# Expert outputs of a mixture-of-experts layer scattered to their final rows

## Chip, cores and metric

The kernel runs on one core of a Trainium2 chip. The metric is the device time of one execution in microseconds (us), the median of several runs.

## What is computed

One step of a streaming encoder for 384 tokens (256 of a prompt, 8 x 16 of running streams) of 1024 numbers each: attention, then a mixture of experts. The change lies in the second half:

```python
idx, wts = route(h, w_router, e_bias)      # 8 of 64 experts for each token
y = (silu(h @ ws1) * (h @ ws3)) @ ws2      # shared expert
for e in range(64):                        # rows of h that chose e
    hid = silu(h[rows_e] @ w1[e]) * (h[rows_e] @ w3[e])
    y[rows_e] += (hid @ w2[e]) * wts_e
out = layer_norm(ALPHA * x + gate * y) * ln2_g + ln2_b
```

An expert's weights are 3 MB (w1, w3 and w2, 1 MB each). There are 384 x 8 = 3072 choices.

## The kernel before

The stages follow one another with a barrier of all engines between: conditioning, projections, attention of the prompt and of the streams, output projection, routing, experts, combine. Choices are kept in blocks of 64 slots. Each of the 64 experts has one block; an expert with more than 64 tokens has extra blocks, for which NBLK = 64 + 47 numbers are reserved. With the inputs used 23 extra blocks are in use, so 87 blocks of 64 slots hold the 3072 choices.

**Routing** (L1217 on) scores, picks eight experts a token, ranks each choice within its expert and so gives it a block and a slot; `t.rows` holds that for each token and choice. Eight matmuls a tile of tokens turn one-hot slots (`SL`) and one-hot blocks times the token's number (`CB`) into `t.tokens`, slot by block, the token that sits there. An empty slot holds token 0. SP meanwhile loads the weights of experts 0 to 3.

**Experts** runs over 64 blocks. Weights have WB = 4 buffers, and so have the gathered rows XG. For expert n PE does the first matmuls of n+1 (L1561), turns the hidden numbers of n (L1602), turns the gathered rows of n+2 (L1551) and multiplies n by w2 (L1610), 64 rows in two halves of 512 columns, which stand on partitions 0 to 63 and 64 to 127 of `Y`. Then it runs the extra blocks of n (`extra`, a loop whose bounds are read from `t.ov`): first matmuls L1575, the turning of the *next* extra block's gathered rows (L1566, `XGo`), hidden numbers L1583, second matmuls L1588. DVE copies the result to `Y` (L1684) or `Yo` (L1673), ACT and DVE do what lies between. SP waits for the copy, stores both halves to `t.y_dram` (L1502; extra blocks L1497) and then asks for the weights of n+4. POOL issues the gathers from `t.h_dram`, each with a copy of 64 indices ahead (L1517 and L1520; extra blocks L1525 and L1528).

The order of POOL's work is written out by hand:

```python
def body(it, i, last):
    extra(pool, at(it, i), gather_next)
    if not last:
        pool.wait_ge(xt_mm, at(it, i, 1))
        gather(at(it, i, WB), i, at(it, i, WB + 1))
```

**Combine** takes the tokens in three tiles of 128. POOL gathers the eight rows of each token with indirect DMAs (L1727) by `t.rows` into eight buffers, two tiles ahead. DVE adds three of the eight with their weights (L1770), PE the other five through diagonal matrices (L1755); then DVE adds, scales, normalises (L1773 to L64), POOL gives the root (L80) and scales tiles 0 and 1 (L1717, L1719), SP stores.

The blocks 64 to 110 of `t.y_dram` are filled with zeros by SP during the attention of the prompt (L632).

## Time and profile before

| | |
|---|---|
| time, median of 3 runs | 1443.95 us (1440.63 to 1446.89) |
| the profiled execution, first to last instruction (span) | 1441.5 us |
| PE busy | 1142.5 us, 79% |
| DVE busy | 467.1 us, 32% |
| POOL busy | 174.2 us, 12% |
| moved by DMA | 382.58 MB, mean 265 GB/s |
| weights of the experts (L1208 to L1210) | 192 DMAs of 1024 KB |

The profile gives for the profiled execution the span and no other time of it; the span lies 2.5 us below the median of the runs and within their range. PE is TensorE, PEld its weight loads, DVE VectorE, ACT ScalarE, POOL GpSimd, SP SyncE, which issues most of the DMAs. A busy share is a mean over stages that are bound by different things, so the stages are read one by one below.

### The profile page before, as it was taken

Reading aid. Unit: us, or ns where it says so; the run is one execution under the profiler, and the core shown is the slowest. Engines: PE = TensorE matmul, PEld = TensorE weight load, DVE = VectorE, ACT = ScalarE, POOL = GpSimd, SP = SyncE. Lnnn points to the kernel's source line nnn. Section 1 sums busy time; section 2 is a strip of 40 time slices with the busy share of each in tenths; the row PEclk is TensorE's granted clock in tenths of the full one; section 3 lists DMA queues with packets and bytes.
Section 4 is the critical chain, followed back from the end, with each engine's and each line's share of the span. In section 5 each row is a group of like instructions: output and inputs, shape, how many; then the busy total and the mean of one; then the engine's idle time right before and its main releaser. Section 6 shows DMA issues by size and latency. Waiting matters only on the chain. (4 is left out here: it accounts for less than half of the span.)

```text
span 1441.5 us, 23491 instructions
## 1 busy us (share of the span) xinstructions
PE 1142.5 (79%) x7919; PEld 741.4 (51%) x7920; DVE 467.1 (32%) x873; ACT 249.1 (17%) x502; POOL 174.2 (12%) x284
## 2 busy tenths in 40 slices
PE   3299999996685799586888887999867698778763
PEld 2197787784564344343555544555544454444421
DVE  4324323337843114774222221222211121111246
ACT  1122212325454000101111111111111011011000
POOL 0001211100000000002120111101110110110055
PEclk9999999996789799787999999999999899898987
DMA  8575786438363861193469899998799999999774
GB/s 290 122 269 193 252 272 216 156 132 295 111 201 108 299 189 69 57 415 103 153 199 376 332 345 387 376 391 294 267 368 372 371 381 379 384 382 380 321 257 151
DMA packets 120488, 382.58 MB, mean 265 GB/s; under 512 B 14501, under 2 KB 31845, under 8 KB 95726
## 3 DMA queue, kind: packets, MB, share of 16 engines
q1 hardware_dynamic: 105742, 338.12, 64.9%
q0 software_dynamic: 12960, 40.53, 9.1%
q10 hardware_dynamic: 1728, 3.15, 0.6%
q8 instruction: 38, 0.62, 0.2%
q14 instruction: 20, 0.16, 0.0%
HBM read 335.37 MB, written 46.37 MB: 265 GB/s over the span
## 5 line engine op out<-in xcount | busy, mean ns | idle before, releaser
L1561 PE MATMUL PS<-W,XT 128*64 128x256 f32 x2048 | 263.0, 413 | 85.5 <-DMA W<-w 83.0
L1561 PEld LDWEIGHTS PS<-W,XT 128*64 128x64 f32 x2048 | 179.6, 149 | 191.9 <-issue 137.9
L1610 PE MATMUL PS<-W,hidT 128*64 128x512 f32 x512 | 124.0, 605 | 2.8 <-DVE hidT L1679 2.0
L1679 DVE COPY hidT<-PS 128x128 f32<-128x128 f32 x64 | 18.7, 292 | 311.6 <-PE PS L1602 310.8
L425 DVE TENSOR_TENSOR w_lo<-raw,w_hi 128x2048 fp32r<-128x2048 f32 x26 | 59.5, 2289 | 148.4 <-ACT w_hi L387 148.4
L1632 ACT ACTIVATE sg<-PS 64x256 f32<-64x256 f32 x64 | 24.2, 378 | 445.3 <-PE PS L1561 445.3
L358 PE MATMUL PS<-w_hi,u_hi 128*128 128x512 f32 x240 | 95.6, 398 | 0.0
L358 PE MATMUL PS<-w_hi,u_lo 128*128 128x512 f32 x240 | 94.8, 395 | 0.0
L358 PE MATMUL PS<-w_lo,u_hi 128*128 128x512 f32 x240 | 94.7, 395 | 0.0
L1575 PE MATMUL PS<-W,XTo 128*64 128x256 f32 x736 | 84.5, 381 | 7.3 <-DVE Yo L1673 6.7
L1575 PEld LDWEIGHTS PS<-W,XTo 128*64 128x64 f32 x736 | 60.4, 137 | 39.8 <-issue 25.5
L1684 DVE COPY Y<-PS 128x512 f32<-128x512 f32 x64 | 44.3, 692 | 95.8 <-PE PS L1610 95.8
L387 ACT CAST w_hi<-raw 128x2048 fp32r<-128x2048 f32 x26 | 49.5, 1903 | 139.9 <-DMA raw<-w_in 108.2
L1520 POOL DMA_INDIRECT XG<-h_rows,ix x64 | 59.2, 925 | 50.6 <-POOL ix L1517 50.6
L1610 PEld LDWEIGHTS PS<-W,hidT 128*64 128x64 f32 x512 | 31.2, 136 | 44.6 <-issue 39.0
L1517 POOL COPY ix<-tokens 64x1 int32 (+1 forms) x64 | 11.6, 181 | 333.1 <-PE PS L1551 268.6
L1588 PE MATMUL PS<-W,hidTo 128*64 128x512 f32 x184 | 44.6, 605 | 8.8 <-DVE hidTo L1670 8.8
L358 PEld LDWEIGHTS PS<-w_hi,u_hi 128*128 128x128 f32 x240 | 45.1, 188 | 12.2 <-issue 1.0
L1114 PE MATMUL PS<-Wa,oaT 128*128 128x512 f32 x96 | 45.3, 628 | 7.0 <-DMA Wa<-p_a 7.0
L358 PEld LDWEIGHTS PS<-w_hi,u_lo 128*128 128x128 f32 x240 | 45.1, 188 | 10.8
L358 PEld LDWEIGHTS PS<-w_lo,u_hi 128*128 128x128 f32 x240 | 45.1, 188 | 10.5
L1551 PE MATMUL PS<-ident,XG 64*128 64x64 f32 x512 | 43.0, 225 | 6.9 <-DMA XG<-h_rows,ix 6.9
(314 smaller groups left out, 1470.6 us busy)
## 6 DMA issues: line engine op xcount, KB each, us to landing
W<-w SPq DMA_DIRECT2D x192, 1024.0 KB, 12.5
raw<-w_in SPq DMA_DIRECT2D x26, 1024.0 KB, 9.1
expert_rows<-Y SPq DMA_DIRECT2D x128, 128.0 KB, 9.1
oaT<-w_ada SPq DMA_DIRECT2D x8, 1536.0 KB, 7.7
expert_rows<-zeros SPq DMA_DIRECT2D x23, 512.0 KB, 6.7
expert_rows<-Yo SPq DMA_DIRECT2D x46, 128.0 KB, 2.9
obT<-w_ada SPq DMA_DIRECT2D x8, 512.0 KB, 8.1
kc<-cache_k_diff SPq DMA_DIRECT2D x8, 512.0 KB, 4.6
```

Of the source, the lines that this page charges most:

```text
L358: mm = pe.matmul(PS[:, n % 5], u, w, start=start, stop=stop)
L387: act.copy(w_hi[:, i % 2].rearrange("p k n -> p (k n)"), t.raw[:, i % 2].rearrange("p k n -> p (k n)")).then_inc(hi_done, 1)
L425: dve.tensor_tensor(w_lo[:, i % 2], t.raw[:, i % 2], w_hi[:, i % 2].bitcast(F32), ALU.subtract).then_inc(lo_done, 1)
L1114: pe.matmul(PS[:, 2 * (m % 2)], t.oaT[:, k, q], Wa[:, c, k], start=k == 0, stop=k == KD - 1)
L1520: pool.indirect_dma_start(XG[:, i], None, t.h_dram, bass.IndirectOffsetOnAxis(ap=ix[:, i:i + 1], axis=0)).then_inc(g_in[i], 16)
L1551: mm = pe.transpose(PS[:, 0, SLOTS * k:SLOTS * k + SLOTS], XG[:, i, P * k:P * k + P], t.ident[0:SLOTS, 0:SLOTS])
L1561: mm = pe.matmul(PS[64 * h:64 * h + 64, 2 + i % 2, 0:F], XT[:, i % 2, k], t.W13[:, i, h, k], start=k == 0, stop=k == KD - 1)
L1575: mm = pe.matmul(PS[64 * h:64 * h + 64, 7, 0:F], XTo[:, k], t.W13[:, i, h, k], start=k == 0, stop=k == KD - 1)
L1588: mm = pe.matmul(PS[64 * h:64 * h + 64, 7], hidTo[:, j], t.W2[:, i, j, CW * h:CW * h + CW], start=j == 0, stop=j == 1)
L1610: mm = pe.matmul(PS[64 * h:64 * h + 64, 5 + i % 2], hidT[:, i % 2, j], t.W2[:, i, j, CW * h:CW * h + CW], start=j == 0, stop=j == 1)
L1632: act.activation(sg[:, i % 2], PS[0:SLOTS, 2 + i % 2, 0:F], ACT.Silu).then_inc(silu_done, 1)
L1684: dve.tensor_copy(Y[:, i % 2], PS[:, 5 + i % 2]).then_inc(yy_ev, 1)
```

## The change

`t.y_dram` gets another layout: 8 x 384 rows of 1024 numbers, by choice and token, as half rows of 512. Routing computes a second list: beside the token of each slot (plus one, so that zero means empty) the choice number times 384, with both in one matmul of 222 columns, once for each 64 partitions. From them come `t.tokens` with a number beyond the last token in empty slots (save in the first four blocks and the first extra one, where it is token 0) and `t.places`, the half row to which each slot's result goes, or a number beyond the end. Gathers and scatters have a bound on the index and skip what lies beyond. In experts POOL writes each result by an indirect DMA of 128 half rows (`scatter`, `scatter_extra`); SP only loads weights, behind PE's last matmul of the expert. POOL writes one block of 64 half rows ahead of all. In combine SP loads 24 plain blocks of 128 rows, each into a buffer of its own. The zero fill goes. `wait_ge` counts follow. The core of it:

```diff
-            sp.wait_ge(t.zeros_done, 1)
-            fills = range(E * SLOTS, NBLK * SLOTS, P)
-            for n in fills:
-                r = min(P, NBLK * SLOTS - n)
-                sp.dma_start(t.y_dram[n:n + r].rearrange("r (a d) -> r a d", a=4),
-                             t.zeros[0:r, :].unsqueeze(1).to_broadcast([r, 4, D // 4])).then_inc(rows_zero, 16)
-            sp.wait_ge(rows_zero, 16 * len(fills))
...
                 for k in range(TOPK):
-                    mm = pe.matmul(PS[0:SLOTS, 5, 0:NBLK], SL[:, n % 2, k], CB[:, n % 2, k], start=n + k == 0, stop=n == NT - 1 and k == TOPK - 1)
+                    for h in range(2):
+                        mm = pe.matmul(PS[SLOTS * h:SLOTS * h + SLOTS, 5, 0:2 * NBLK], SL[:, n % 2, k],
+                                       CB[:, n % 2, k].rearrange("p a x -> p (a x)"), start=n + k == 0, stop=n == NT - 1 and k == TOPK - 1)
...
-                dve.tensor_scalar(CB[:, n % 2], CBf[:, :, :], tk[:, n:n + 1], None, ALU.mult).then_inc(code_done, 1)
+                link(dve.tensor_scalar(CB[:, n % 2, :, 0], CBf[:, :, :], tk1[:, n:n + 1], None, ALU.mult))
+                dve.tensor_tensor(CB[:, n % 2, :, 1], CBf[:, :, :], kr[:, :].unsqueeze(2).to_broadcast([P, TOPK, NBLK]),
+                                  ALU.mult).then_inc(code_done, 1)
             dve.wait_ge(list_mm, NT)
             link(dve.memset(t.tokens[:, NBLK:NBLK + 1], 0))
-            dve.tensor_copy(t.tokens[:, 0:NBLK], PS[0:SLOTS, 5, 0:NBLK])
+            link(dve.tensor_scalar(empty, PS[:, 5, 0:NBLK], 0.0, EMPTY, ALU.is_equal, ALU.mult))
+            link(dve.scalar_tensor_tensor(t.tokens[:, 0:NBLK], PS[0:SLOTS, 5, 0:NBLK], -1.0, empty[0:SLOTS], ALU.add, ALU.add))
+            for c0, c1 in ((0, WB), (E, E + 1)):
+                link(dve.tensor_scalar(t.tokens[:, c0:c1], PS[0:SLOTS, 5, c0:c1], -1.0, 0.0, ALU.add, ALU.max))
+            link(dve.tensor_scalar(sl_a, PS[:, 5, NBLK:2 * NBLK], 2.0, half[:, 0:1], ALU.mult, ALU.add))
+            link(dve.scalar_tensor_tensor(sl_b, PS[:, 5, 0:NBLK], 2.0, sl_a, ALU.mult, ALU.add))
+            dve.scalar_tensor_tensor(t.places[:, :], sl_b, -2.0, empty, ALU.add, ALU.add)
...
-            def store_extra(g):
-                sp.wait_ge(o_ye, g + 2)
-                for h in range(2):
-                    sp.dma_start(t.y_dram[bass.ds((g + E) * SLOTS, SLOTS), CW * h:CW * h + CW], Yo[64 * h:64 * h + 64, :]).then_inc(o_out, 16)
+            def extra_read(g):
+                sp.wait_ge(o_y, g + 1)
+                stand_alone(sp)
             def body(it, i, last):
-                sp.wait_ge(yy_ev, at(it, i, 1))
-                for h in range(2):
-                    sp.dma_start(t.y_dram[bass.ds(at(it, i) * SLOTS, SLOTS), CW * h:CW * h + CW], Y[64 * h:64 * h + 64, i % 2]).then_inc(y_out[i % 2], 16)
-                extra(sp, at(it, i), store_extra)
+                sp.wait_ge(yy_mm, at(it, i, 1))
+                stand_alone(sp)
                 if not last:
+                    extra(sp, at(it, i), extra_read)
                     load_expert(sp, t, at(it, i, WB), i)
-            sp.sem_inc(o_out, 32)
             loops(sp, body)
             for i in range(2):
-                sp.wait_ge(y_out[i], 32 * E // 2)
+                sp.wait_ge(y_out[i], 16 * E // 2)
             total = sp.value_load(t.ov[0:1, E:E + 1], min_val=0, max_val=XB)
-            sp.wait_ge(o_out, total * 32 + 32)
+            sp.wait_ge(o_out, total * 16 + 16)
...
+                                        bounds_check=TOK - 1, oob_is_err=False).then_inc(g_in[i], 16)
+            def scatter(e, i, n):
+                pool.wait_ge(yy_ev, n)
+                pool.tensor_copy(to[:, i % 2:i % 2 + 1], t.places[:, bass.ds(e, 1)]).then_inc(to_done, 1)
+                pool.wait_ge(to_done, n)
+                stand_alone(pool)
+                pool.indirect_dma_start(t.y_dram, bass.IndirectOffsetOnAxis(ap=to[:, i % 2:i % 2 + 1], axis=0), Y[:, i % 2], None,
+                                        bounds_check=2 * TOPK * TOK - 1, oob_is_err=False).then_inc(y_out[i % 2], 16)
+            def scatter_extra(g):
+                pool.wait_ge(o_ye, g + 2)
+                pool.tensor_copy(too[:, 0:1], t.places[:, bass.ds(g + E, 1)]).then_inc(o_to, 1)
+                pool.wait_ge(o_to, g + 1)
+                stand_alone(pool)
+                pool.indirect_dma_start(t.y_dram, bass.IndirectOffsetOnAxis(ap=too[:, 0:1], axis=0), Yo[:, :], None,
+                                        bounds_check=2 * TOPK * TOK - 1, oob_is_err=False).then_inc(o_out, 16)
             def gather_next(g):
                 pool.tensor_copy(ixo[:, 0:1], t.tokens[:, bass.ds(g + E + 1, 1)]).then_inc(o_ix, 1)
                 pool.wait_ge(o_ix, g + 2)
                 stand_alone(pool)
-                pool.indirect_dma_start(XGo[:, :], None, t.h_dram, bass.IndirectOffsetOnAxis(ap=ixo[:, 0:1], axis=0)).then_inc(o_in, 16)
+                pool.indirect_dma_start(XGo[:, :], None, t.h_dram, bass.IndirectOffsetOnAxis(ap=ixo[:, 0:1], axis=0),
+                                        bounds_check=TOK - 1, oob_is_err=False).then_inc(o_in, 16)
+            def extra_step(g):
+                gather_next(g)
+                scatter_extra(g)
+            pool.dma_start(t.y_dram[0:SLOTS, :], t.X[0:SLOTS, 0, 0:CW]).then_inc(o_out, 16)
+            pool.wait_ge(o_out, 16)
...
             def body(it, i, last):
-                extra(pool, at(it, i), gather_next)
                 if not last:
                     pool.wait_ge(xt_mm, at(it, i, 1))
                     gather(at(it, i, WB), i, at(it, i, WB + 1))
+                scatter(at(it, i), i, at(it, i, 1))
+                extra(pool, at(it, i), extra_step)
...
-        G = sb("G", [P, TOPK, D])
+        G = sb("G", [P, NT, TOPK, D])
...
-            def gather(n):
-                for k in (3, 0, 4, 1, 5, 2, 6, 7):
-                    if n and k < OWN:
-                        pool.wait_ge(row_dve, OWN * (n - 1) + k + 1)
-                    elif n:
-                        pool.wait_ge(row_pe, REST * (n - 1) + k - OWN + 1)
-                    pool.indirect_dma_start(G[:, k], None, t.y_dram, bass.IndirectOffsetOnAxis(ap=t.rows[:, n, k:k + 1], axis=0)).then_inc(row_in[k], 16)
-            gather(0)
-            gather(1)
             for n in range(NT):
                 rsqrts(pool, ln, n)
-                if n + 2 < NT:
-                    gather(n + 2)
                 if n < NT - 1:
                     scale(n)
         @block.sync
         def _(sp):
+            rows = t.y_dram.rearrange("(k n p h) x -> n k p (h x)", k=TOPK, n=NT, h=2)
+            for n in range(NT):
+                for k in (3, 0, 4, 1, 5, 2, 6, 7):
+                    sp.dma_start(G[:, n, k], rows[n, k]).then_inc(row_in[n][k], 16)
...
-    t.y_dram = nc.dram_tensor("expert_rows", (NBLK * SLOTS, D), F32, kind="Internal").ap()
+    t.y_dram = nc.dram_tensor("expert_rows", (TOPK * TOK * 2, CW), F32, kind="Internal").ap()
...
-            pool.memset(t.zeros[:, :], 0.0).then_inc(t.zeros_done, 1)
```

Left out here: `tk1` is the token's number plus one, `kr` the choice times 384, `half` 0 or 1 by the partition's half; the other gathers get the same bound.

On POOL, in the experts' stage, an expert's work stood in this order before, from its extra blocks (if any) to the gather for the expert four on. `XGo` and `ixo` are the gathered rows of an extra block and their indices.

```order
L1470 ISA
L1525 ISA
L1525 COPY ixo<-tokens 64x1
L1526 REGISTER_ALU
L1528 DMA XGo<-h_rows,ixo 64x1024
L1470 REGISTER_ALU
L1470 COMPARE_AND_BRANCH
L1469 UNCONDITIONAL_BRANCH
L1517 COPY ix<-tokens 64x1
L1520 DMA XG<-h_rows,ix 64x1024
```

That is the extra blocks first, then the next gather. On POOL now, from the gather for the expert four on:

```order
L1528 DMA XG<-h_rows,ix 64x1024
L1534 COPY to<-places 128x1
L1537 DMA expert_rows<-Y,to 6144x512
L1478 TENSOR_LOAD ov
L1478 ISA x2
L1479 TENSOR_LOAD ov
L1479 ISA x2
L1480 COMPARE_AND_BRANCH
L1481 UNCONDITIONAL_BRANCH
L1481 ISA
L1552 ISA
L1552 COPY ixo<-tokens 64x1
```

The copy of `ixo` and the gather of `XGo` stood at the head, ahead of the gather of XG; now the gather of XG and the scatter of Y, which waits for the Y copy of this expert, stand ahead of them. Inside the loop over extra blocks, also on POOL, now:

```order
L1552 COPY ixo<-tokens 64x1
L1553 REGISTER_ALU
L1555 DMA XGo<-h_rows,ixo 64x1024
L1543 ISA
L1543 COPY too<-places 128x1
L1546 DMA expert_rows<-Yo,too 6144x512
L1481 REGISTER_ALU
L1481 COMPARE_AND_BRANCH
L1480 UNCONDITIONAL_BRANCH
```

A scatter of Yo has come behind each gather of XGo, and so ahead of the next one. On POOL in combine there stood before:

```order
L1727 DMA G<-expert_rows,rows 128x1024 x16
L80 TENSOR_TENSOR rstd<-mv,power 128x1
L1727 DMA G<-expert_rows,rows 128x1024 x8
L1717 TENSOR_TENSOR acc<-acc,vec 128x1024
L1719 TENSOR_TENSOR acc<-acc,vec 128x1024
L80 TENSOR_TENSOR rstd<-mv,power 128x1
```

On POOL in combine there stands now:

```order
L1747 UNCONDITIONAL_BRANCH
L81 TENSOR_TENSOR rstd<-mv,power 128x1
L1753 TENSOR_TENSOR acc<-acc,vec 128x1024
L1755 TENSOR_TENSOR acc<-acc,vec 128x1024
L81 TENSOR_TENSOR rstd<-mv,power 128x1
```

The 24 gathers are gone from POOL; on SP there stand at that place:

```order
L1450 UNCONDITIONAL_BRANCH
L1762 UNCONDITIONAL_BRANCH
L1767 DMA G<-expert_rows 128x1024 x24
L1771 DMA y_prompt<-acc 128x1024 x2
L1771 DMA y_sample<-acc 128x1024
```

They are the first that SP does in the stage, with no wait between them.

## Rows read from the trace of the kernel before

**Rows 1.** The page, section 2: memory rate in 40 slices of the span.

```profile
GB/s 290 122 269 193 252 272 216 156 132 295 111 201 108 299 189 69 57 415 103 153 199 376 332 345 387 376 391 294 267 368 372 371 381 379 384 382 380 321 257 151
```

**Rows 2.** Sums by stretch: from:to, length, busy (instructions), granted clock, DMA share, GB/s.

```profile
688.00:1043.00 355.00, 311.79 (x2450) 185.03 (x2450) 78.02 (x147) 47.25 (x98) 54.59 (x100) 0.99 0.87 314
1043.00:1372.00 329.00, 254.58 (x1806) 152.13 (x1802) 59.05 (x111) 34.13 (x71) 34.66 (x63) 0.92 0.99 369
```

**Rows 3.** PE's waits 688 to 1043 (first two) and 1043 to 1372: total, times, longest.

```profile
PE PS L1561 <- DMA W<-w: 14.3, 6, 5.7
PE PS L1566 <- DMA XGo<-h_rows,ixo: 0.4, 1, 0.4
PE PS L1561 <- DMA W<-w: 68.7, 28, 4.8
```

**Rows 4.** Order of time 693 to 711: start, duration, engine, line [idle before, releaser].

```profile
694.42 0.69 DVE L1684 COPY Y<-PS 128x512 f32<-128x512 f32 x1 [1.44 <-PE PS L1610]
697.84 0.71 PE L1566 MATMUL PS<-ident,XGo 64*128 64x64 f32 x8
699.70 0.92 POOL L1528 DMA_INDIRECT XGo<-h_rows,ixo  x1 [0.78 <-POOL ixo L1525]
701.85 0.69 DVE L1673 COPY Yo<-PS 128x512 f32<-128x512 f32 x1 [2.11 <-PE PS L1588]
706.29 0.71 PE L1566 MATMUL PS<-ident,XGo 64*128 64x64 f32 x8
```

**Rows 5.** POOL's groups (count, busy and mean ns, idle before), and one row in time.

```profile
L1727 POOL DMA_INDIRECT G<-expert_rows,rows x24 | 26.4, 1101 | 58.9 <-ACTq L1698 51.4 <-issue 6.0 <-DVEq L1771 0.9
797.11 0.18 POOL L1525 COPY ixo<-tokens 64x1 int32 x1 [0.41 <-issue]
```

**Rows 6.** DMA issues 665 to 700, 800 to 900, 700 to 750: median us to landing.

```profile
XG<-h_rows,ix POOLq DMA_INDIRECT x5, 3.8
...
XG<-h_rows,ix POOLq DMA_INDIRECT x10, 7.6
...
expert_rows<-Yo SPq DMA_DIRECT2D x11, 128.0 KB, 2.4
```

**Rows 7.** PE in order of time, two experts' first matmuls.

```profile
1231.05 5.44 PE L1561 MATMUL PS<-W,XT 128*64 128x256 f32 x32 [3.57 <-DMA W<-w]
...
1240.97 3.67 PE L1561 MATMUL PS<-W,XT 128*64 128x256 f32 x32 [1.73 <-DMA W<-w]
```

**Rows 8.** Y copies in order of time: first and last of 14.

```profile
1219.66 0.69 DVE L1684 COPY Y<-PS 128x512 f32<-128x512 f32 x1 [1.54 <-PE PS L1610]
...
1345.37 0.69 DVE L1684 COPY Y<-PS 128x512 f32<-128x512 f32 x1 [1.44 <-PE PS L1610]
```

**Rows 9.** DMA view, 600 to 660 us: memory rate in 40 slices.

```profile
GB/s 0 0 0 142 208 5 67 321 365 363 391 416 410 426 421 426 426 415 421 426 421 415 415 426 421 421 426 426 415 426 415 426 404 322 175 172 123 172 161 41
```

**Rows 10.** DVE in order of time, routing of tile 0.

```profile
651.63 1.08 DVE L1427 TENSOR_TENSOR CBf<-io,cf 128x888 f32<-128x888 f32 x1
```

**Rows 11.** Last stage in order of time.

```profile
1376.57 3.07 DVE L1764 TENSOR_SCALAR diag<-ident,wts 128x128 f32<-128x128 f32 x15 [4.40 <-PEq L1440]
1395.27 1.22 DVE L1773 TENSOR_TENSOR acc<-acc,PS 128x1024 f32<-128x1024 f32 x1 [3.74 <-PE PS L1755]
1401.71 0.81 DVE L64 TENSOR_SCALAR acc<-acc,mv,rstd 128x1024 f32<-128x1024 f32 x1 [0.70 <-POOL rstd L80]
1402.67 4.15 DVE L1770 SCALAR_TENSOR_TENSOR acc<-G,wts,acc 128x1024 f32<-128x1024 f32 x3
...
1419.49 0.81 DVE L64 TENSOR_SCALAR acc<-acc,mv,rstd 128x1024 f32<-128x1024 f32 x1 [6.79 <-POOL rstd L80]
1420.45 8.12 DVE L1770 SCALAR_TENSOR_TENSOR acc<-G,wts,acc 128x1024 f32<-128x1024 f32 x3
...
1438.49 0.33 SPq L1743 DMA_DIRECT2D y_sample<-acc  x1
```

**Rows 12.** SP's waits: total, times, longest.

```profile
SPq L599 <- PEq L599: 29.5, 1, 29.5
```

More of the change, by code:

```diff
@@ L42 @@
 NBLK = E + XB
+EMPTY = 1.0e6
 ROUTED_SCALE = 2.5
@@ L1240, in routing @@
         code, code2 = sb("code", [P, E]), sb("code2", [P, E])
-        ck, si, ci = sb("ck", [P, TOPK]), sb("si", [P, TOPK], I32), sb("ci", [P, TOPK], I32)
+        ck, ri, si, ci = sb("ck", [P, TOPK]), sb("ri", [P, TOPK], I32), sb("si", [P, TOPK], I32), sb("ci", [P, TOPK], I32)
         sf, cf = sb("sf", [P, TOPK]), sb("cf", [P, TOPK])
         SL = sb("SL", [P, 2, TOPK, SLOTS], F16)
-        CB = sb("CB", [P, 2, TOPK, NBLK], F16)
-        CBf = sb("CBf", [P, TOPK, NBLK])
+        CB = sb("CB", [P, 2, TOPK, 2, NBLK], F16)
+        CBf = sb("CBf", [P, TOPK, NBLK], F16)
+        kr_i, kr = sb("kr_i", [P, TOPK], I32), sb("kr", [P, TOPK])
+        half = sb("half", [P, 1])
+        empty, sl_a, sl_b = (tmp[:, :, :].rearrange("p k e -> p (k e)")[:, NBLK * i:NBLK * i + NBLK] for i in range(3))
         sh_g, sh_h, sh_T = sb("sh_g", [P, 2, F]), sb("sh_h", [P, NT, F]), sb("sh_T", [P, 2, 2, P])
@@ L1346, in _ @@
             link = make_link(dve, dve_step)
-            dve.wait_ge(iota_done, 3)
-            link(dve.tensor_copy(io[:, :], io_i[:, :]))
+            dve.wait_ge(iota_done, 4)
+            link(dve.tensor_copy(io[:, :], io_i))
+            link(dve.tensor_copy(kr[:, :], kr_i[:, :]))
+            link(dve.memset(half[0:SLOTS, :], 0.0))
+            link(dve.memset(half[SLOTS:P, :], 1.0))
             link(dve.tensor_copy(tk[:, :], tk_i[:, :]))
+            link(dve.tensor_scalar(tk1[:, :], tk[:, :], 1.0, None, ALU.add))
             link(dve.tensor_scalar(tie[:, :, :], gi[:, :, :], 0.0, None, ALU.is_gt))
@@ L1417, in _ @@
                 link(dve.tensor_reduce(ck[:, :], tmp[:, :, :], AX.X, ALU.add))
[L1418 to L1420 removed]
+                link(dve.tensor_copy(ri[:, :], ck[:, :]))
+                link(dve.tensor_scalar(si[:, :], ri[:, :], SLOTS - 1, None, ALU.bitwise_and))
+                link(dve.tensor_scalar(ci[:, :], ri[:, :], 6, None, ALU.logical_shift_right))
                 link(dve.tensor_copy(sf[:, :], si[:, :]))
@@ L1442, in experts @@
         sem = t.phase_semaphore
-        XG = sb("XG", [SLOTS, WB, D])
+        XG, XGo = sb("XG", [SLOTS, WB, D]), sb("XGo", [SLOTS, D])
         XT = sb("XT", [P, 2, KD, SLOTS])
@@ L1446, in experts @@
         Y = sb("Y", [P, 2, CW])
-        ix = sb("ix", [SLOTS, WB], I32)
-        XGo, XTo = sb("XGo", [SLOTS, D]), sb("XTo", [P, KD, SLOTS])
+        ix, to = sb("ix", [SLOTS, WB], I32), sb("to", [P, 2], I32)
+        XTo = sb("XTo", [P, KD, SLOTS])
         sgo, hido, hidTo = sb("sgo", [SLOTS, F]), sb("hido", [SLOTS, F]), sb("hidTo", [P, 2, SLOTS])
         Yo = sb("Yo", [P, CW])
-        ixo = sb("ixo", [SLOTS, 1], I32)
+        ixo, too = sb("ixo", [SLOTS, 1], I32), sb("too", [P, 1], I32)
         g_in = [sem(f"g_in{i}") for i in range(WB)]
@@ L1533, in _ @@
             pool.wait_ge(o_ix, 1)
-            pool.indirect_dma_start(XGo[:, :], None, t.h_dram, bass.IndirectOffsetOnAxis(ap=ixo[:, 0:1], axis=0)).then_inc(o_in, 16)
+            pool.indirect_dma_start(XGo[:, :], None, t.h_dram, bass.IndirectOffsetOnAxis(ap=ixo[:, 0:1], axis=0),
+                                    bounds_check=TOK - 1, oob_is_err=False).then_inc(o_in, 16)
             def body(it, i, last):
-                extra(pool, at(it, i), gather_next)
                 if not last:
@@ L1704, in combine @@
         ln = layer_norm_state(t, sb, sem, "_7")
-        row_in = [sem(f"row_in{k}") for k in range(TOPK)]
-        row_dve, row_pe, sum_ev = sem("row_dve"), sem("row_pe"), sem("sum_ev")
+        row_in = [[sem(f"row_in{n}_{k}") for k in range(TOPK)] for n in range(NT)]
+        sum_ev, row_pe = sem("sum_ev"), sem("row_pe")
         diag_done, normed, scaled, y_done, fin_out = sem("diag_done"), sem("normed"), sem("scaled"), sem("y_done"), sem("fin_out")
@@ L1924, in streaming_layer @@
         t.wts = scoped(ctx, "wts", [P, NT, TOPK])
-        t.rows = scoped(ctx, "rows", [P, NT, TOPK], I32)
+        t.places = scoped(ctx, "places", [P, NBLK], I32)
         t.tokens = scoped(ctx, "tokens", [SLOTS, NBLK + 1], I32)
```

31 lines of the change are left out of this document (13 added, 18 removed).

## The prediction

> **What bounds the kernel now.** I read the page first (the 40 slices), then the sums by stretch, then the waits of PE in those stretches, then the order of time around one extra block and around the last stage. From slice 21 to 37, about 760 to 1370 us, the memory rate is 267 to 391 GB/s [rows 1]. This is the experts' stage, 688 to 1372 us, nearly half of the span, and most of the change lies in it. The sums by stretch [rows 2] split it in two. From 688 to 1043 us (28 experts and 21 of the 23 extra blocks) PE is busy 312 of 355 us and the DMA share is 0.87. From 1043 to 1372 us (36 experts, two extra blocks) the DMA share is 0.99 and PE is busy 255 of 329 us. The waits of PE agree [rows 3]: for weights it waits 14.3 us in the first part and 68.7 us in the second. So the first part is bound by PE's chain, the second by bytes. What relieves DMA helps in the second; what delays PE inside an extra block hurts in the first.
>
> **Experts, first part: a new wait.** In both kernels PE runs an extra block right behind its expert: 32 matmuls (L1575), then the turning of the *next* extra block's rows (L1566), which needs the gather for it. Before, POOL issues that gather as soon as the rows' buffer is free. In the pair of extra blocks shown [rows 4] it is issued at 699.70 us and needed at 706.29, by L1566; PE waits for such gathers 0.4 us in all [rows 3]. After the change the same gather stands behind the scatter of the expert's own rows, and that waits for the Y copy, which ends when PE is already in the extra block. The chain from the Y copy's end: copy of `to` 0.18 us, the gap of 0.78 that every copy of indices has before its DMA, the scatter's issue 1.10 (128 rows, taken from L1727, [rows 5]), 0.41 for the two loads and the branch, as between a gather and the `ixo` copy at 797.11, copy of `ixo` 0.18, gap 0.78 [rows 4, 5]: the gather issues 3.45 us after the Y copy. It lands 3.8 us later where the queues are idle and 7.6 where they are full [rows 6]. PE needs it at 697.84 when the Y copy ended at 695.11 [rows 4], that is after 2.73 us. The stall is 3.45 + 3.8 - 2.73 = 4.5 us with idle queues and 3.45 + 7.6 - 2.73 = 8.3 with full ones. A second or third block of one expert has the scatter of Yo ahead of its gather: 3.35 us from the Yo copy's end to the issue, and PE is there 3.75 us after that end (702.54 to 706.29), so 3.4 to 7.2 us.
>
> Experts 1, 2, 3, 6, 9, 10, 16, 18, 19, 21, 23, 25, 26 and 27 of the routed inputs have extra blocks in this part: 14 first ones, 7 later ones. The part gets longer with fewer bytes in it, so the queues empty; I take values near the idle end, 5.3 us for the first (landing 4.6) and 3.6 for the later (landing 4.0): 14 x 5.3 + 7 x 3.6 = 99 us. From both ends: 87 to 167 us.
>
> The rule in the Trainium skill, "DMA: Bandwidth & Descriptors", section on the anatomy of one DMA on the gpsimd path, gives such a transfer 2.0 us plus bytes over 436 GB/s, 2.6 us for 64 rows of 4 KB as an estimate; the trace's 3.8 stands against it. By the rule the stalls would be 21 x 1.2 = 25 us shorter and the time about 1505.
>
> Idleness also costs clock. After 3.57 us of waiting the 32 matmuls took 5.44 us, after 1.73 us they took 3.67 [rows 7]; the granted clock is 0.92 in the second part against 0.99 in the first [rows 2]. I charge 1.8 us behind each of the 14 longer stalls, 25 us; ends: nothing, and 38 for all 21. Against this, the weight waits of the first part (14.3 us) vanish. First part: 99 + 25 - 14 = **+110**.
>
> **Experts, second part: fewer bytes.** 13 experts from 1219.66 to 1345.37 us take 9.67 us each [rows 8]. An expert's weights are three DMAs of 1024 KB, 3.15 MB; at 423 GB/s, the rate of the stretch with weights alone [rows 9], they take 7.4 us. So the gather and the store of 64 slots cost the other 2.2 us. The last 36 experts and their 2 extra blocks hold 1068 rows in 2432 slots, 0.44. With empty slots skipped both ways, 2.2 becomes about 1.0 and the period 8.4: 36 x 1.2 = 43 us at most. Two extra blocks now stall 6 to 8 us each with their clock (-15), and the deeper buffer at the part's start was worth something already; I take **-26**, ends 0 (skipped slots cost as much as full ones) and -43. Weights are requested some 2 us earlier, behind PE's end instead of the Y copy and two stores; in a full queue that changes nothing, in the first part PE doesn't wait for them: 0. The scatter itself has pieces of 2 KB as the stores had, and DVE's wait for a free Y is two experts back, so 0.
>
> **Routing.** DVE is the chain there to its end. Each of three tiles gains a multiply of 888 elements; nearest is L1427 with 1.08 us [rows 10]: 3.3 us. The multiply that stays reads half-width numbers and writes strided: its price kept. Behind the last list matmuls stand six more small operations of 0.2 to 0.3 us: 1.7. The list has 16 matmuls of 222 columns instead of 8 of 111: 1 us. The new constants at the start lie under the wait for the first sigmoid. **+6** (ends 3 and 9). Then POOL writes one block and waits for it before its first gather, which PE waits for: an issue and a landing like the stores' 2.4 us [rows 6], **+2.6**.
>
> **Last stage.** Before, combine starts at 1376.6 us, and the norm of tile 1 gets its root from POOL only at 1419.49, 6.8 us after it could, since the gathers of tile 2 and a scaling stand ahead on POOL [rows 11]. Now SP loads 24 blocks of 512 KB into their own buffers, 12.6 MB, 30 us at 423 GB/s, and POOL is free. Worked through from the start: a block each 1.24 us, tile 0's last landed at 13 (an issue and a landing of 3 ahead), PE's last two matmuls 2, DVE's steps to the norm 7.2 (1395.27 to 1402.52): tile 0 at 22 instead of 26. Three sums 8.1 (beside POOL, below) and 7.2: tile 1 at 37 instead of 44. The same and two last operations of 1.25 for tile 2: 55 instead of 62. POOL's scaling then runs beside DVE's sums, and such a run of three took 8.12 us against 4.15 alone [rows 11]; that is in these numbers and gives back about 4. **-7** (ends 0 and -14). Its start moves by **+1.5**: the last rows leave by POOL's copy, gap and indirect DMA instead of two stores of SP.
>
> **Zero fill.** 24 writes go. SP stood 29.5 us at that stage's end waiting for PE [rows 12], so they were hidden: 0.
>
> Sum: 6 + 2.6 + 110 - 26 - 7 + 1.5 = +87 us on the profiled span of 1441.5, so 1528.6; the median of the runs is 2.5 above that span: 1531, rounded to **1530**.
>
> **Rivals.** (1) Traffic decides. If the gather for the next extra block still came in time, stalls and clock loss (124 us) would go and the rest is 87 - 124 = -37: 1407, faster. For it: DMA share 0.87 to 0.99 all through the stage, and about 45% of the moved slots are empty (3072 rows in 5568). The point is 37 us over 23 extra blocks, 1.6 us each, so a landing about 4.3 us behind the Y copy; against it, the issue alone comes 3.45 us after, and the landing takes 3.8 more. (2) Full queues: the landing is 7.6 everywhere. 14 x 3.0 + 7 x 3.6 + 13 for clock = +80: 1610. For it the share of 0.87; against it, the stage idles more while PE stalls. (3) Milder: idle landings, no clock loss, the full 43 in the second part: 110 becomes 87 - 14 = 73, -26 becomes -43: 1530 - 37 - 17 = 1476. (4) The change doesn't do what it says: skipped slots still occupy the queues. The saving of 26 is gone: 1556.
>
> **Chances.** Forecast 0.58, milder 0.14, full queues 0.12, slots not saved 0.06, traffic decides 0.08, 0.02 for no change. A difference under 0.5% can't be told from none here. The range 1470 to 1585 takes in the forecast with its bounds, the milder case and (4), and leaves out (1), no change and most of (2), about 0.2. Faster 0.08, same 0.02, slower 0.90.
>
> **What would show it.** Right: PE waits for the gather of XGo before it turns the next extra block's rows, some 4 to 6 us in each of 23 blocks, 100 us in all; the first part about 465 us instead of 355, at a lower DMA share and granted clock; periods near 8.4 us at the end; tile 1's root no longer late. Wrong: XGo waits under 40 us in all, late periods still 9.6 us, or routing longer by more than 9.

## The result and the profile after

The changed kernel takes **1545.58 us** (median of 4 runs, 1544.47 to 1550.05) against 1443.70 (median of 4) for the kernel before on the same chip: a ratio of **1.072, 95% interval 1.069 to 1.075**. Its profiled execution has a span of 1544.0 us, 102.5 more than before, at a mean granted TensorE clock of 0.871 (before 0.925).

The page of the kernel after, section 2: clock, DMA share and memory rate in 40 slices.

```profile
PEclk9599999976998996887887998988889898989877
DMA  7657765520538614822365787765649995999853
GB/s 272 170 199 256 270 233 189 173 72 1 171 118 288 172 64 166 325 83 84 119 244 178 307 287 300 267 231 187 258 151 393 384 386 200 393 404 377 313 221 157
```

The kernel after, sums by stretch, cut at the same work as [rows 2]: from the first expert's result to the 29th's (28 experts, 21 extra blocks), and on to the 64th's.

```profile
688.00:1158.00 470.00, 358.34 (x2450) 200.36 (x2448) 77.79 (x148) 47.22 (x98) 115.48 (x196) 0.85 0.59 218
1158.00:1475.00 317.00, 255.06 (x1802) 147.45 (x1799) 58.63 (x111) 34.11 (x71) 82.25 (x140) 0.90 0.90 348
```

The first part went from 355 us to 470, with its DMA share down from 0.87 to 0.59 and the clock from 0.99 to 0.85; in slices 23 to 30, counted from 1, the rate lies between 151 and 307 GB/s where it was 267 to 391 [rows 1]. (The prediction's slices 21 to 37 are counted from 0.) The second part is 11 us shorter.

The kernel after, PE's waits: the first three rows from 688 to 1158 us, the last two from 1158 to 1475.

```profile
PE PS L1602 <- DMA XGo<-h_rows,ixo: 83.9, 20, 8.8
PE PS L1597 <- DMA W<-w: 10.3, 4, 3.8
PE PS L1619 <- DVE hido L1703: 0.5, 1, 0.5
PE PS L1597 <- DMA W<-w: 48.0, 23, 4.8
PE PS L1602 <- DMA XGo<-h_rows,ixo: 10.1, 2, 6.3
```

Against [rows 3], the wait for XGo has grown from 0.4 to 83.9 us and the wait for weights has shrunk only from 14.3 to 10.3. Where it comes from is seen in the same two extra blocks as in [rows 4]. The kernel after, in order of time (start, duration, engine, line, [idle before, releaser]):

```profile
693.86 0.69 DVE L1720 COPY Y<-PS 128x512 f32<-128x512 f32 x1 [1.44 <-PE PS L1646]
694.63 0.18 POOL L1534 COPY to<-places 128x1 int32<-128x1 int32 x1 [1.81 <-DVE Y L1720]
695.69 1.04 POOL L1537 DMA_INDIRECT expert_rows<-Y,to  x1 [0.89 <-POOL to L1534]
696.94 0.18 POOL L1552 COPY ixo<-tokens 64x1 int32 x1 [0.20 <-issue]
...
697.98 0.96 POOL L1555 DMA_INDIRECT XGo<-h_rows,ixo  x1 [0.87 <-POOL ixo L1552]
...
702.34 1.01 PE L1602 MATMUL PS<-ident,XGo 64*128 64x64 f32 x8 [5.07 <-DMA XGo<-h_rows,ixo]
...
703.95 3.68 PE L1624 MATMUL PS<-W,hidTo 128*64 128x512 f32 x8 [0.38 <-DVE hidTo L1706]
...
708.59 5.67 PE L1611 MATMUL PS<-W,XTo 128*64 128x256 f32 x32 [0.96 <-DVE Yo L1709]
...
711.75 0.96 POOL L1555 DMA_INDIRECT XGo<-h_rows,ixo  x1 [0.85 <-POOL ixo L1552]
...
714.69 0.68 PE L1602 MATMUL PS<-ident,XGo 64*128 64x64 f32 x8 [0.43 <-DMA XGo<-h_rows,ixo]
```

The Y copy ends at 694.55, the gather is issued 3.43 us later, and PE gets its rows at 702.34, having stood still for 5.07 us. Behind that wait the eight second matmuls take 3.68 us and the next block's 32 first ones 5.67. The same two in the kernel before:

```profile
699.79 1.94 PE L1588 MATMUL PS<-W,hidTo 128*64 128x512 f32 x8 [0.38 <-DVE hidTo L1670]
...
702.69 3.67 PE L1575 MATMUL PS<-W,XTo 128*64 128x256 f32 x32 [0.96 <-DVE Yo L1673]
```

In the second block the gather is late again, issued 3.31 us after the Yo copy; but PE is slow and comes to it late too, so it waits only 0.43 us. The groups of the page say it for the whole run; first the kernel before, then the kernel after:

```profile
L1588 PE MATMUL PS<-W,hidTo 128*64 128x512 f32 x184 | 44.6, 605 | 8.8 <-DVE hidTo L1670 8.8
```

```profile
L1602 PE MATMUL PS<-ident,XGo 64*128 64x64 f32 x192 | 22.4, 281 | 94.0 <-DMA XGo<-h_rows,ixo 94.0
L1624 PE MATMUL PS<-W,hidTo 128*64 128x512 f32 x184 | 76.5, 980 | 8.8 <-DVE hidTo L1706 8.8
```

The same 184 matmuls keep PE busy for 76.5 us instead of 44.6 (980 ns each instead of 605; they overlap), and 94.0 us of waiting stand ahead of L1602.

The last stage of the kernel after (DVE in order of time): its first work, the norms of tiles 0 and 1, and the run of three sums between them.

```profile
1484.00 3.10 DVE L1792 TENSOR_SCALAR diag<-ident,wts 128x128 f32<-128x128 f32 x15 [8.49 <-PEq L1450]
...
1506.76 0.81 DVE L65 TENSOR_SCALAR acc<-acc,mv,rstd 128x1024 f32<-128x1024 f32 x1 [0.70 <-POOL rstd L81]
1507.73 8.02 DVE L1798 SCALAR_TENSOR_TENSOR acc<-G,wts,acc 128x1024 f32<-128x1024 f32 x3 [0.15 <-DVE acc L65]
...
1522.19 0.81 DVE L65 TENSOR_SCALAR acc<-acc,mv,rstd 128x1024 f32<-128x1024 f32 x1 [0.66 <-POOL rstd L81]
```

Tile 1 no longer waits 6.79 us for its root [rows 11]. Its norm comes 38.2 us after the stage's first work, where it came 42.9 after it. The sums still take 8.02 us.

### The profile page after: what moved, and what is told of

It reads as the page before. It is cut to its first block and busy times, and to the rows that moved or that the text cites. A ratio compares the mean times of both kernels' runs of the same rounds, so it can differ in the third digit from the quotient of the medians.

```text
span 1544.0 us, 23651 instructions
## 1 busy us (share of the span) xinstructions
PE 1181.5 (77%) x7943; PEld 748.3 (48%) x7944; DVE 475.7 (31%) x886; ACT 248.8 (16%) x502; POOL 257.8 (17%) x435
## 5 line engine op out<-in xcount | busy, mean ns | idle before, releaser
L1597 PE MATMUL PS<-W,XT 128*64 128x256 f32 x2048 | 266.3, 418 | 60.3 <-DMA W<-w 58.3
L1611 PE MATMUL PS<-W,XTo 128*64 128x256 f32 x736 | 92.2, 407 | 6.9 <-DVE Yo L1709 6.7
L1602 PE MATMUL PS<-ident,XGo 64*128 64x64 f32 x192 | 22.4, 281 | 94.0 <-DMA XGo<-h_rows,ixo 94.0
L1624 PE MATMUL PS<-W,hidTo 128*64 128x512 f32 x184 | 76.5, 980 | 8.8 <-DVE hidTo L1706 8.8
L1537 POOL DMA_INDIRECT expert_rows<-Y,to x64 | 65.6, 1026 | 56.9 <-POOL to L1534 55.7
L1602 PEld LDWEIGHTS PS<-ident,XGo 64*128 64x128 f32 x192 | 18.9, 186 | 104.2 <-issue 103.8
L318 POOL DMA_DIRECT2D mod<-hT x32 | 16.8, 532 | 210.5 <-DVE hT L434 210.2
L1587 PE MATMUL PS<-ident,XG 64*128 64x64 f32 x512 | 43.2, 226 | 11.0 <-DMA XG<-h_rows,ix 10.3
```

The costliest lines, as they stand in the source:

```text
L1537: pool.indirect_dma_start(t.y_dram, bass.IndirectOffsetOnAxis(ap=to[:, i % 2:i % 2 + 1], axis=0), Y[:, i % 2], None, bounds_check=2 * TOPK ...
L1587: mm = pe.transpose(PS[:, 0, SLOTS * k:SLOTS * k + SLOTS], XG[:, i, P * k:P * k + P], t.ident[0:SLOTS, 0:SLOTS])
L1597: mm = pe.matmul(PS[64 * h:64 * h + 64, 2 + i % 2, 0:F], XT[:, i % 2, k], t.W13[:, i, h, k], start=k == 0, stop=k == KD - 1)
L1602: mm = pe.transpose(PS[:, 1, SLOTS * k:SLOTS * k + SLOTS], XGo[:, P * k:P * k + P], t.ident[0:SLOTS, 0:SLOTS])
L1611: mm = pe.matmul(PS[64 * h:64 * h + 64, 7, 0:F], XTo[:, k], t.W13[:, i, h, k], start=k == 0, stop=k == KD - 1)
L1624: mm = pe.matmul(PS[64 * h:64 * h + 64, 7], hidTo[:, j], t.W2[:, i, j, CW * h:CW * h + CW], start=j == 0, stop=j == 1)
```

## Experiments

Ratios are to the kernel before, run on the same chip; the interval is 95%. "First part" and "second part" are the stretches above, from the results' copies to `Y` in the trace.

### The gather for an extra block one earlier

The changed kernel, with one place moved: POOL asks for the rows of extra block g + 2 ahead of the scatter of block g, as soon as PE has emptied the buffer. One gather more stands ahead of the loops, and SP waits at the end for the last. (Left out: `t.tokens` gets one more column of zeros.)

```diff
             def extra_step(g):
-                gather_next(g)
+                gather_next(g + 1)
                 scatter_extra(g)
...
+            gather_next(0)
             def body(it, i, last):
...
             sp.wait_ge(o_out, total * 16 + 16)
+            sp.wait_ge(o_in, total * 16 + 32)
```

> The changed kernel with one difference in order: each gather for an extra block is issued one extra block earlier, ahead of the expert's scatter. If the late gather is what costs (94 us of waits of TensorE on it in the changed kernel, and the low clock behind them), those waits go to under 5 us, the first 28 experts take about 345 us instead of 470, and the kernel takes about 1415 us (ratio to the kernel before 0.97 to 0.99). If the scatters themselves, their software queue or GpSimd's load cost the time, the waits may go but the part stays over 420 us and the time over 1500.

Measured: **1409.37 us, ratio 0.978 (0.975 to 0.981)**: 136 us less than the changed kernel, and faster than the kernel before. Sums by stretch, first and second part:

```profile
692.00:1042.00 350.00, 313.80 (x2454) 186.63 (x2452) 78.29 (x148) 47.26 (x98) 115.44 (x196) 0.99 0.79 292
1042.00:1344.00 302.00, 244.12 (x1800) 143.25 (x1795) 58.39 (x111) 34.12 (x71) 82.31 (x140) 0.94 0.95 365
```

No wait for XGo is left, PE's busy time of the first part is 313.8 us instead of 358.3, and the clock is back at 0.99. POOL is as busy as in the changed kernel (115.4 us of the first part), it issues the same scatters, and they land as late (median 6.8 us, after 6.9). So neither POOL's load nor the indirect scatter makes the kernel slow: it is the place of one gather.

### The wait alone, in the kernel before

The kernel before, with its own layout, stores, and no skipping; on POOL the gather of XG goes ahead, and the loop over extra blocks waits for the Y copy.

```diff
-                extra(pool, at(it, i), gather_next)
                 if not last:
                     pool.wait_ge(xt_mm, at(it, i, 1))
                     gather(at(it, i, WB), i, at(it, i, WB + 1))
+                pool.wait_ge(yy_ev, at(it, i, 1))
+                stand_alone(pool)
+                extra(pool, at(it, i), gather_next)
```

> The kernel before with only the order changed: GpSimd gathers for the expert four on, waits for the Y copy, and only then gathers for the extra blocks. No scatter, no skipped slots, no other layout. Late gather theory: the chain behind the Y copy is the scatter's 2.1 us shorter than in the changed kernel, so 2.4 to 6 us of stall for the first extra block of an expert and little for the later ones, in all 35 to 85 us and 10 to 25 us of clock: 1490 to 1545 us (ratio 1.03 to 1.07). Rival, that the scatters cost the time: no change, ratio under 1.01.

Measured: **1575.46 us, ratio 1.093 (1.089 to 1.097)**. More than was expected: this one edit costs more than the whole change. PE's waits over the stage, and one of them in order of time:

```profile
PE PS L1568 <- DMA XGo<-h_rows,ixo: 108.2, 16, 9.7
```

```profile
692.86 0.69 DVE L1686 COPY Y<-PS 128x512 f32<-128x512 f32 x1 [1.44 <-PE PS L1612]
...
695.15 0.18 POOL L1525 COPY ixo<-tokens 64x1 int32 x1 [4.40 <-issue]
696.12 0.92 POOL L1528 DMA_INDIRECT XGo<-h_rows,ixo  x1 [0.79 <-POOL ixo L1525]
...
704.63 1.09 PE L1568 MATMUL PS<-ident,XGo 64*128 64x64 f32 x8 [8.27 <-DMA XGo<-h_rows,ixo]
```

POOL's own chain is shorter here, 2.57 us from the Y copy's end to the issue instead of 3.43. What is longer is the rest: 8.5 us until PE has 64 rows, against 4.4 in the changed kernel for the block shown above. Only the first extra block of an expert waits here, 16 times in all, as was expected.

Why it costs more than the whole change is seen in the stretches. The first part takes 473.6 us, 118 more than before and 3 more than in the changed kernel: nearly the same loss, with waits for XGo of 92.7 us where the changed kernel has 83.9. The second part takes 344.4 us, where the changed kernel has 316.9, and this is most of the difference between the two: the waits are here too, and the gain by skipped slots is not. The next experiments ask what skipping and the rows themselves are worth.

### Without the zero fill

The kernel before without its 24 writes of zeros; the index range of extra blocks is cut to the 23 in use, so that no unwritten row can be addressed.

```diff
-            sp.wait_ge(t.zeros_done, 1)
-            fills = range(E * SLOTS, NBLK * SLOTS, P)
-            for n in fills:
...
-            sp.wait_ge(rows_zero, 16 * len(fills))
```

> The kernel before without the zero fill, and with room for the 23 extra blocks in use instead of 47, nothing else. In the changed kernel everything before routing came 6.5 us earlier than in the kernel before. If the zero fill was not hidden after all, this kernel starts routing 5 to 7 us earlier and the ratio is 0.995 to 0.997. If it was hidden, as the prediction says, the ratio is 1.000 within 0.001 and the 6.5 us are scatter between executions or come from elsewhere.

Measured: 1441.14 us, ratio 1.000 (0.998 to 1.002). The zero fill was hidden.

### Nothing skipped

The changed kernel, with its empty slots used: they gather row 0 and write their half rows to places beyond those that are read.

```diff
-            for c0, c1 in ((0, WB), (E, E + 1)):
+            for c0, c1 in ((0, NBLK),):
                 link(dve.tensor_scalar(t.tokens[:, c0:c1], PS[0:SLOTS, 5, c0:c1], -1.0, 0.0, ALU.add, ALU.max))
+            link(dve.tensor_scalar(empty, PS[:, 5, 0:NBLK], 0.0, None, ALU.is_equal))
+            link(dve.tensor_scalar(sl_b, io[:, 0:NBLK], float(P), dump[:, 0:1], ALU.mult, ALU.add))
+            link(dve.tensor_tensor(empty, empty, sl_b, ALU.mult))
...
```

> The changed kernel with nothing skipped: empty slots gather token 0 and scatter to spare rows of their own behind the table, two more small operations in routing. If skipped slots save bytes in proportion to the rate, the last 36 experts take 317 + 36 x 0.7 = 342 us and the time is 1560 to 1575 us; by the prediction's price of 1.2 us for an expert, 360 us and 1585. If skipping saves nothing, the time stays within 3 us of the changed kernel's 1545.6.

Measured: **1607.16 us, ratio 1.118 (1.113 to 1.122)**, 62 us more than with skipping and above both expectations. PE's waits over the stage:

```profile
PE PS L1606 <- DMA XGo<-h_rows,ixo: 134.8, 23, 9.8
```

The waits for XGo are 41 us longer than the 94.0 of the changed kernel; the first part is 32 us longer and the second 29. With full slots a late gather still lands after a median of 4.0 us (3.5 to 8.7), against 3.8 in the changed kernel (2.5 to 7.9). But in 10 of the 16 first blocks PE gets its rows only 6.7 to 8.9 us after the issue, which in the changed kernel happens in 2. In the kernel with the wait alone it is 10 of 16 too, with 7.6 to 9.9 us. The queues are fuller in both: the DMA share of the first part is 0.63 and 0.67, against 0.59.

### Empty slots gather different rows

Empty slots in one gather all load row 0. A repeated row could be what makes a full gather late. Here each partition's empty slots load that partition's own row; first in the kernel with nothing skipped, then in the kernel before.

```diff
-            for c0, c1 in ((0, NBLK),):
-                link(dve.tensor_scalar(t.tokens[:, c0:c1], PS[0:SLOTS, 5, c0:c1], -1.0, 0.0, ALU.add, ALU.max))
+            link(dve.tensor_scalar(sl_a[0:SLOTS], PS[0:SLOTS, 5, 0:NBLK], 0.0, tk1[0:SLOTS, 0:1], ALU.is_equal, ALU.mult))
+            link(dve.scalar_tensor_tensor(t.tokens[:, 0:NBLK], PS[0:SLOTS, 5, 0:NBLK], -1.0, sl_a[0:SLOTS], ALU.add, ALU.add))
```

> The kernel of e4 with one number changed: empty slots gather the token of their own partition's number instead of all of them token 0. As many bytes are moved as there. In e4 one gather of an extra block landed some 4 us later than in the changed kernel. If that comes from the bytes of empty slots, this kernel takes 1607 us as e4 did (within 6). If it comes from many slots that read one and the same row, the waits of TensorE on those gathers fall from 135 us to under 110 and the time to 1560 to 1585 us.

> The kernel before with the same edit alone: empty slots gather the row of their partition's number (two more small operations in routing, one in its start). If repeated reads of one row cost DMA time, the last 36 experts, which wait for weights, take 5 to 15 us less than 328 and the ratio is 0.990 to 0.997. If a row costs the same wherever it lies, the ratio is 1.000 to 1.002.

Measured: 1609.46 us, ratio 1.116 (1.112 to 1.120), and 1443.29 us, ratio 1.001 (0.998 to 1.003). The repeated row costs nothing; this idea falls.

### The weights alone

The changed kernel with every slot marked empty: no gather or scatter of the experts' loops moves a row, while all are issued. Left out are thus the experts' input rows and results; the last stage loads rows of `h` in their place.

```diff
-            link(dve.tensor_scalar(empty, PS[:, 5, 0:NBLK], 0.0, EMPTY, ALU.is_equal, ALU.mult))
+            link(dve.tensor_scalar(empty, PS[:, 5, 0:NBLK], 0.0, EMPTY, ALU.is_ge, ALU.mult))
...
-                    sp.dma_start(G[:, n, k], rows[n, k]).then_inc(row_in[n][k], 16)
+                    sp.dma_start(G[:, n, k], t.h_dram[P * n:P * n + P]).then_inc(row_in[n][k], 16)
```

> The changed kernel with every slot marked empty, so that gathers after the first four and the first extra one fetch nothing and scatters write nothing; the last stage loads rows of h in place of the results. The experts' stage then moves weights alone. The prediction took 423 GB/s for them, 7.4 us an expert. If that is right, experts 48 to 60 take 7.4 to 7.6 us each where DMA bounds them; if weights come at the mean rate of the whole stage, 385 GB/s, they take 8.2 us, and the saving by skipped slots is the 0.6 us an expert that the changed kernel shows and not 1.2.

Measured: 1453.25 us, ratio 1.007 (1.003 to 1.011). First and last of 13 Y copies, then the issues from 700 to 1100 us (median us to landing), then PE's waits over the stage:

```profile
1272.48 0.69 DVE L1720 COPY Y<-PS 128x512 f32<-128x512 f32 x1 [1.58 <-PE PS L1646]
...
1363.16 0.69 DVE L1720 COPY Y<-PS 128x512 f32<-128x512 f32 x1 [1.44 <-PE PS L1646]
```

```profile
expert_rows<-Y,to POOLq DMA_INDIRECT x26, 6.3
XGo<-h_rows,ixo POOLq DMA_INDIRECT x21, 2.0
```

```profile
PE PS L1602 <- DMA XGo<-h_rows,ixo: 67.2, 22, 5.2
```

The 12 periods take (1363.16 - 1272.48) / 12 = 7.56 us, near the prediction's 7.4 for weights alone. An extra block's gather that brings nothing lands in 2.0 us, one of the live rows in 3.8 (the changed kernel), one of 64 rows in 4.0 (nothing skipped) and 4.9 (the wait alone). The Trainium skill, "DMA: Bandwidth & Descriptors", section on the anatomy, has 2.0 us of fixed cost: the empty gather agrees. The estimate that the prediction made from its figures for 64 rows, 2.6 us, is not borne out: the rows cost 2.0 to 2.9 us on top, not 0.6. The load of the queues weighs more than the rows: the experts' own gathers, as empty as these but issued beside the weights, land here after 6.3 us (7.9 in the changed kernel, 8.3 with nothing skipped). Even with no rows at all PE waits 67.2 us, about 3 in each block, since POOL issues the gather 3.4 us late: so much belongs to the order alone.

### Nothing skipped, gather one earlier; and each skip alone

Now the same question without the stalls: the kernel with the earlier gather (1409 us), with neither skip, with only the scatters skipping, and with only the gathers skipping. The edits are those above, applied to that kernel.

> The kernel of e1 (gathers for extra blocks one earlier) with nothing skipped, as in e4. No late gather is left, so what remains between this kernel and e1 is the price of empty slots alone. At the 0.7 us an expert that the second part gained (328 to 302 us in e1), and less in the first part, which TensorE bounds: 25 to 35 us over e1, 1435 to 1445 us, ratio 0.995 to 1.003. If skipping was worth the 61 us that lay between e4 and the changed kernel, 1470 us. The second part should be within 4 us of the 328 us of the kernel before.

> The kernel with the gathers for extra blocks one earlier (1409.4 us, ratio 0.978), in which empty slots of a gather again load row 0, while the scatter still skips them. With both skips undone that kernel took 1452.3 (ratio 1.0085), so the two skips are worth 43 us. Theory A, the price goes by bytes in either direction: a gather of 64 rows and a scatter of 64 rows each move 256 KB, so each skip is worth half, 21 us: 1431, and the second part (36 experts) is 14 us longer than 302. Theory B, small pieces decide: the scatter has 128 pieces of 2 KB, the gather 64 of 4 KB, and the scatter's skip is worth two thirds: 1424. Theory C, reads against reads: gathers compete with the weights' reads and stores hardly do: the gather's skip is worth 30 or more: 1440.

> The counterpart: the gathers skip empty slots, and each empty slot of a scatter writes its half row beyond the rows that are read. Theory A: 1431, second part 14 us longer than 302. Theory B: 1438. Theory C: 1422 or less. In all of them the two gains add up to about 43 us; if they don't, one of the two skips gives only once the other is there.

| gathers | scatters | us | ratio (interval) | first part | second part |
|---|---|---|---|---|---|
| skip | skip | 1409.37 | 0.978 (0.975 to 0.981) | 349.8 | 302.2 |
| skip | full | 1422.26 | 0.985 (0.980 to 0.990) | 351.7 | 312.6 |
| full | skip | 1442.48 | 1.002 (0.999 to 1.004) | 356.5 | 327.6 |
| full | full | 1452.34 | 1.009 (1.006 to 1.011) | 359.6 | 329.8 |

The DMA queue of POOL in the page, with both skips, with full scatters alone and with full gathers alone (packets, MB, share of 16 engines):

```profile
q0 software_dynamic: 16592, 30.38, 6.6%
```

```profile
q0 software_dynamic: 16592, 40.59, 8.2%
```

```profile
q0 software_dynamic: 16592, 40.95, 9.2%
```

The scatters' skip leaves out 10.2 MB and is worth 13 us where the gathers skip, the gathers' leaves out 10.6 MB and is worth 33 where the scatters do; each alone, from nothing skipped, gives 10 and 30. Bytes alone don't set the price, nor do small pieces, since the scatter's are the smaller: the third theory holds. That gathers cost more because they and the weights are both reads is its reason, and was not tested apart. Without the gathers' skip the kernel with the earlier gather can't be told from before (1.002); with both skips it is 31 us faster.

### Scaling on DVE

The kernel with the earlier gather; the multiplication and the addition that POOL does for tiles 0 and 1 go to DVE.

```diff
-                if n < NT - 1:
-                    scale(n)
...
-                if n < NT - 1:
-                    dve.sem_inc(normed, 1)
-                else:
-                    dve.wait_ge(y_done, NT - 1)
-                    link(dve.tensor_tensor(a, a, vec[:, 2], ALU.mult))
-                    dve.tensor_tensor(a, a, vec[:, 3], ALU.add).then_inc(y_done, 1)
+                link(dve.tensor_tensor(a, a, vec[:, 2], ALU.mult))
+                dve.tensor_tensor(a, a, vec[:, 3], ALU.add).then_inc(y_done, 1)
```

> The kernel of e1 with the last scaling of tiles 0 and 1 on VectorE too, so that GpSimd works beside none of its sums. If the sums of three take 8 us instead of 4.2 because GpSimd works beside them, each of two tiles gains 3.8 us and pays 2.5 us: the last stage is 2 to 3 us shorter and the time about 1407 us. If the sums are slow for another reason (they read rows that DMA is writing beside), the stage is 5 us longer: 1414 us.

Measured: 1408.89 us, ratio 0.977 (0.974 to 0.980). The sums take half as long:

```profile
1382.52 1.23 DVE L1809 TENSOR_TENSOR acc<-acc,vec 128x1024 f32<-128x1024 f32 x1
1383.78 1.23 DVE L1810 TENSOR_TENSOR acc<-acc,vec 128x1024 f32<-128x1024 f32 x1
1384.92 3.92 DVE L1800 SCALAR_TENSOR_TENSOR acc<-G,wts,acc 128x1024 f32<-128x1024 f32 x3
```

Twice 4.1 us less in the sums, against twice 2.46 for the two operations. From the last Y copy to the end the profiled execution is 3.5 us shorter, of which this sum gives 3.3; the total can't be told from the kernel it starts from.

## Why the prediction was right, step by step

The forecast was 1530 us, in a range of 1470 to 1585; 1545.6 was measured. The new wait was the one named, at the place named. Terms in us of the profiled execution:

| term | forecast | measured |
|---|---|---|
| routing and the written block | +8.6 | +6.1 |
| first part | +110 | +114.7 |
| second part | -26 | -11.0 |
| start of the last stage | +1.5 | +4.1 |
| last stage | -7 | -4.9 |
| stages ahead of routing | 0 | -6.5 |
| sum | +87 | +102.5 |

**The stall.** The issue was forecast 3.45 us behind the Y copy (its terms add up to 3.43); it is 3.43 in the block shown, and mostly 3.6 in the others. Behind the Yo copy 3.35; it is 3.31. The 14 first stalls were put at 5.3 us and average 5.3, from 3.6 to 8.8. The seven later ones were put at 3.6 and average 1.4: the forecast had PE reach the gather at its full-clock pace, but behind the first stall the 32 matmuls take 5.67 us, which covers 2 us of the second. The XGo stalls total 84 us, where 99 were forecast.

**The clock.** Forecast 25 us. PE's busy time of the first part rose from 311.8 to 358.3 for the same work; some of that 46.5 us lies where PE would have waited anyhow: the waits for `hido` (L1583 before, L1619 after) fell from 11 us to 0.5. The kernel before:

```profile
PE PS L1583 <- DVE hido L1667: 11.1, 20, 0.6
```

(The 2 us in each later block that replace stall are counted once, in the smaller stalls.) So the clock cost some 35 us net, 10 more than forecast, and the stalls 15 less: together about 119 us (83.5 + 46.5 - 11), forecast 124. The split between the two was off, their sum was not. The kernel with the earlier gather shows both vanish together: 313.8 us busy, 0.99.

**Weight waits.** The prediction let all 14 us of the first part vanish; 10.3 stayed. Three of the four waits, 9.6 us of them, lie close together between the XGo stalls of 892.87 and 956.08 us, among the experts 11 to 15 that have no extra block. There the DMA share of 0.59 says nothing: it is a mean over stretches with stalls and stretches without. The kernel after, PE in order of time:

```profile
919.39 3.67 PE L1597 MATMUL PS<-W,XT 128*64 128x256 f32 x32 [2.60 <-DMA W<-w]
...
939.06 6.48 PE L1597 MATMUL PS<-W,XT 128*64 128x256 f32 x32 [3.23 <-DMA W<-w]
```

**Second part: the step that failed.** "2.2 becomes about 1.0" took the cost of a slot's rows as proportional to the rows that move. The same 13 periods as in [rows 8], the kernel after:

```profile
1329.02 0.69 DVE L1720 COPY Y<-PS 128x512 f32<-128x512 f32 x1 [1.54 <-PE PS L1646]
...
1444.35 0.69 DVE L1720 COPY Y<-PS 128x512 f32<-128x512 f32 x1 [1.44 <-PE PS L1646]
```

They take 8.87 us each, where 9.67 were measured before and 8.4 forecast; with weights alone they take 7.42. So of the 2.2 us 0.8 went, not 1.2. From the kernel with nothing skipped and the earlier gather to the one with both skips the second part falls by 27.6 us, not 43, and the gathers' skip is worth most of it. The two late gathers were priced well: PE waits 10.1 us for them, and the second part is 14.7 us longer than in the kernel with the earlier gather, where 15 with their clock had been charged. The prediction took 17 us off its 43 for stalls and the buffer at the start; 17 off 27.6 gives about -11, as measured.

**The last stage and its start.** Tile 0's norm came at 22.8 us, forecast 22; tile 1's at 38.2, forecast 37; the last operation ended at 56.9, forecast 55. From the last Y copy to the stage's first work it is 9.2 us instead of 5.1. The prediction put this down to the last scatter's longer issue, but that is not the main part: the last scatter, with the queues empty, lands 2.5 us after its issue, as the stores do [rows 6], and the kernel with the wait alone, which has SP's stores and no scatter, is as late:

```profile
1504.43 0.69 DVE L1686 COPY Y<-PS 128x512 f32<-128x512 f32 x1 [2.04 <-PE PS L1612]
...
1514.04 3.08 DVE L1766 TENSOR_SCALAR diag<-ident,wts 128x128 f32<-128x128 f32 x15 [8.92 <-PEq L1440]
```

The three kernels (before, without the zero fill, and before with different rows) whose POOL does not wait for the last Y copy have 4.8 to 5.1 us here, all ten whose POOL waits for it 9.2 to 9.6. So it is that wait, behind which POOL still reads the bounds of the extra blocks; which step behind it takes the time no trace here shows.

**Routing** came within 2.5 us. The first stages were 6.5 us shorter with no edit in them; over the profiled executions of all thirteen kernels the start of routing lay between 598.0 and 607.7 us (with the zero fill 600.6 to 607.7, without it 598.0 to 604.4), and the kernel without the fill is no faster, so this is taken as scatter between executions. **The zero fill** at 0 was right.

**What cancelled.** In the first part the stalls were 15 us too high, the clock and the weight waits 10 each too low, which leaves it 5 us off. The second part was 15 us too hopeful, and the stages ahead of routing gave 6.5 back. So the total is off by 15.5 us, and its terms, added without their signs, by some 60.

**The rivals.** "Traffic decides" named 1407 us if the gather came in time: the first experiment, which brings it in time, took 1409. That the stall had only its size against it there was the right reading, but the closeness is luck in part. The rival's sum kept the 15 us charged for the two late gathers of the second part, which would have gone too, and the 43 us for skipped slots were about as much too high. "Full queues" fell for this kernel: the gather for an extra block lands after a median of 3.8 us, the idle value of [rows 6]; that the stall itself empties the queues was the prediction's reason, and the DMA share of 0.59 agrees. "Slots not saved" fell: 62 us in this kernel, 43 in the one without stalls.

## What to carry to other kernels

When an engine issues both prefetches and write-backs in program order, look at each prefetch that the change puts behind a write-back, and count from the result's end to the landing of the prefetch: here 3.4 us of issuing and 4 of landing (8 where the queues were full), in 23 blocks, turned a gain of 31 us into a loss of 102. The repair was to ask one block earlier, in the same buffer. Price a short stall on TensorE at the wait plus the slower matmuls behind it, and price later stalls at the slower pace.
